# Late experts' weights from two DMA queues: every second item issued by ScalarE

### What is the reference?

```python
D_MODEL, N_GROUPS, EXPERTS_PER_GROUP, TOP_K, D_EXPERT = 2048, 4, 8, 2, 512
...
    def expert_block(args):
        xb, e = args
        return (jax.nn.silu(xb @ w_gate[e]) * (xb @ w_up[e])) @ w_down[e]
...
    y = y_pad[dest] * w_sorted[:, None].astype(h.dtype)
    out = jax.ops.segment_sum(y, tok_sorted, num_segments=n_tok)
```

### What was edited?

The second gate item and the second up item of experts 5 to 31 are issued by ScalarE, each behind the copy of the gate or up sums of the expert before. SP keeps the first gate item and the first up item. The last group of four experts is unrolled for ScalarE, so that the last expert issues nothing. Bytes, slots and TensorE's order stay as they are.

```diff
-            def load_late(e, used):
-                for at in range(2 * EI):
+            def load_late(e, used, items=range(2 * EI)):
+                for at in items:
 
                     sp.wait_ge(q["chunk_used"], used + (at + 1))
                     item(e, at)
...
                 with sp.Fori(FULL + 1, NE) as e:
-                    load_late(e, e * (2 * EI) + ((FULL + 1) * ECH - (FULL + 1) * 2 * EI))
+                    load_late(e, e * (2 * EI) + ((FULL + 1) * ECH - (FULL + 1) * 2 * EI), range(0, 2 * EI, 2))
...
-            def late(i, ple=False):
+            def next_item(e, at):
+
+                src, dst = expert_chunk(core, w, at // EI, at % EI, e + 1, at)
+                act.dma_start(dst, src).then_inc(landed[at], 16)
+
+            def late(i, ple=False, final=False):
 
                 for q4 in range(4):
                     e = i * 4 + q4
+                    more = not (final and q4 == 3)
                     used = e * (2 * EI) + ((FULL + 1) * ECH - FULL * 2 * EI)
                     act.wait_ge(q["chunk_used"], used + EI)
                     nc.scalar.activation(gu[:, 0, :], ps[:, GATE, :], ACT.Copy).then_inc(q["gu_copied"], 1)
+                    if more:
+                        next_item(e, EI - 1)
                     act.wait_ge(q["gate_folded"], e + 1)
...
                     act.wait_ge(q["chunk_used"], used + 2 * EI)
                     nc.scalar.activation(gu[:, 1, :], ps[:, UP, :], ACT.Copy).then_inc(q["gu_copied"], 1)
+                    if more:
+                        next_item(e, 2 * EI - 1)
...
-                with act.Fori(FULL // 4 + 1, groups) as i:
+                with act.Fori(FULL // 4 + 1, groups - 1) as i:
                     late(i)
+                late(groups - 1, final=True)
```

### What did one profiled run look like?

How to read it: one execution, slowest core, us unless ns; L and a number is a source line. 1 busy time by engine, 2 the same in 40 slices (tenths; PEclk the granted TensorE clock), 3 DMA queues, 4 the chain that set the end, 5 groups by cost and what they waited for, 6 DMA issues and landing times.

```text
span 1475.5 us, 25135 instructions
## 1 busy us (share of the span) xinstructions
PE 1352.8 (92%) x10754; PEld 822.6 (56%) x10755; DVE 476.6 (32%) x1201; ACT 254.9 (17%) x601; POOL 53.2 (4%) x85
## 2 busy tenths in 40 slices
PE   9999999999999899798788888788888899999996
PEld 7899999988897344243333333333333444444442
DVE  3667665676686113011111001010100022222226
ACT  2212221313212221121101111011011111111114
POOL 1000000200050000000000000000000000000003
PEclk9999999999999989999989899998998799999998
DMA  9566334489795999999999999999999999999992
GB/s 353 209 192 244 143 144 144 179 311 359 273 401 223 428 397 427 429 421 417 427 430 428 428 429 428 429 428 430 428 428 430 424 423 413 427 426 428 427 426 84
DMA packets 66509, 527.86 MB, mean 358 GB/s; under 512 B 6223, under 2 KB 28887, under 8 KB 31335
## 3 DMA queue, kind: packets, MB, share of 16 engines
q1 hardware_dynamic: 64176, 524.41, 86.6%
q10 hardware_dynamic: 2248, 2.21, 0.4%
HBM read 512.33 MB, written 14.26 MB: 357 GB/s over the span
## 4 chain that ended last, share of the span: by engine, by line
PE 35%; DMA 34%; DVE 2%; issue 1%; POOL 1%; ACT 0%; DVEq 0%; ACTq 0%; POOLq 0%
DMA raw<-in_w_up 28%; PE ps L2240 8%; PE ps L2553 7%; PE ps L2609 6%; PE ps L2564 3%; DMA raw<-in_w_down_cuts 3%; PE ps L291 3%; PE ps L1453 2%; DMA more<-in_w_up 1%; DMA more<-in_w_down 1%; PE ps L1584 1%; PE ps L2215 1%; PE ps L2253 1%; PE ps L2605 1%; PE ps L2264 1%
## 5 line engine op out<-in xcount | busy, mean ns | idle before, releaser
L2240 PE MATMUL ps<-raw,xT 128*32 128x512 f32 x1488 | 200.9, 672 | 88.7 <-DMA raw<-in_w_up 59.7
L1468 DVE TENSOR_TENSOR xT<-ps,ffn_gain 128x512 f32<-128x512 f32 x33 | 22.8, 692 | 489.9 <-PE ps L2215 489.9
L2240 PEld LDWEIGHTS ps<-raw,xT 128*32 128x32 f32 x1488 | 43.1, 115 | 211.6 <-DMA raw<-in_w_up 86.5
L182 PE MATMUL ps<-mixT_hT,raw 128*128 128x264 f32 x608 | 137.7, 387 | 0.8 <-DVE more L602 0.5
L291 PE MATMUL ps<-mixT_hT,raw 128*128 128x132 f32 x960 | 127.8, 279 | 2.5 <-PEq L1047 1.7
L182 PEld LDWEIGHTS ps<-mixT_hT,raw 128*128 128x128 f32 x608 | 114.6, 190 | 21.5 <-ACT mixT_hT L522 1.0
L2609 PE MATMUL ps<-more,space 128*128 128x512 f32 x256 | 123.4, 611 | 0.0
L291 PEld LDWEIGHTS ps<-mixT_hT,raw 128*128 128x128 f32 x960 | 116.1, 190 | 7.8 <-issue 6.2
L1453 PE MATMUL ps<-x_res,mine 128*32 128x512 f32 (+1 forms) x792 | 109.3, 670 | 0.3 <-DVE mine L1918 0.3
L2253 PEld LDWEIGHTS ps<-fold,mixT_hT 128*128 128x128 f32 x512 | 69.2, 210 | 47.3 <-issue 38.1
L2791 DVE TENSOR_TENSOR x_res<-ps,x_res 128x512 f32<-128x512 f32 x51 | 35.3, 692 | 158.3 <-PE ps L2609 151.2
(11 more groups left out here) (447 smaller groups left out, 1357.4 us busy)
## 6 DMA issues: line engine op xcount, KB each, us to landing
raw<-in_w_gate SPq DMA_DIRECT2D x62, 2048.0 KB, 16.4
raw<-in_w_down_cuts SPq DMA_DIRECT2D x40, 2048.0 KB, 15.0
more<-in_w_up SPq DMA_DIRECT2D x32, 2048.0 KB, 15.2
raw<-in_w_up SPq DMA_DIRECT2D x31, 2048.0 KB, 16.5
raw<-in_mix_chunks SPq DMA_DIRECT2D x59, 1024.0 KB, 6.2
more<-in_w_down_cuts SPq DMA_DIRECT2D x15, 2048.0 KB, 15.8
more<-in_w_down SPq DMA_DIRECT2D x8, 2048.0 KB, 15.7
more<-in_w_gate_cuts SPq DMA_DIRECT2D x8, 2048.0 KB, 19.3
```

Source lines behind the costliest of these rows:

```text
L182: return nc.tensor.matmul(ps[:, j, 0:NT], core.raw[:, q % NCH, k * GW + j * P:k * GW + (j + 1) * P], xT[:, core.groups[g].k0 + c * CK + k, ...
L1468: core.nc.vector.tensor_tensor(rt["xT"].rearrange("p k (i s) -> p k i s", i=EI), core.ps[:, 2, :].rearrange("p (k i s) -> p k i s", k=EK, ...
L2240: last = nc.tensor.matmul(ps[own, (GATE, UP)[m], :], xT[:, k, i * SLOTS:(i + 1) * SLOTS], weights, start=(i == 0 and k < 4), stop=(i == EI ...
```

### How fast was the old version?

| what | value |
|---|---|
| time, median of 3 runs | 1474.16 us (1473.38 to 1476.24) |
| the profiled execution: its time, its span | 1477.2 us, 1475.5 us |
| PE busy | 1352.8 us (92%) |
| ACT busy | 254.9 us (17%) |
| queue q1 (all of SP's loads) | 524.41 MB, 86.6% of the 16 engines' span |
| queue q10 | 2.21 MB, 0.4% |
| chain that ended last | PE 35%, DMA 34%, of it raw<-in_w_up 28% |

### What happened to the run time?

Change in run time: +0.43%.

The kernel took 1480.12 us (median of 20 executions, 1477.26 to 1496.04) against 1475.05 us before on the same chips: ratio 1.0043, 95% interval 1.003 to 1.0057. The ratio goes by all executions: the two medians lie 5.1 us apart (1.0034), the two means 6.3 us (1.0043). The kernel is slower by some 5 to 6 us. The profiled execution took 1480.49 us, span 1478.7; that of before has a span of 1475.5, so the two traces show 3.2 us of the loss.

A forecast was written before the change was run, and what follows sets the result against it. The prediction took the 16 DMA engines, always busy at 428 to 430 GB/s, as the bound. It summed 1474.2 + 0, and perhaps 0.5 us for the turn to the down steps, expecting 1474.5 us, range 1469 to 1482.

The forecast's parts named there:

- no change: Whole kernel: time within 0.2% of before, chance 0.62; expected 1474.5 us.
- the case given 0.23: Whole kernel: slower by over 0.2%, chance 0.23.
- The bytes and the rate: Late experts: no byte is removed; 8.39 MB an expert at 428 GB/s takes 19.6 us, DMA engines always busy.
- The strongest case against the forecast: Late loads, 540 us: two queues taking turns lower the engines to 417 GB/s, costing some 14 us, 1488 us.
- ScalarE's late issue: Late experts: ScalarE issues after its 0.60 us copy; 0.7 us off 16.4 us from issue to landing leaves the engines fed.
- sharing the engines changes the order of landing, not their sum: From the sixth expert on: a second queue before the same engines reorders landings without adding time; 0 us.
- over three slots of four are outstanding on average: Late experts: 16.4 us to land over 4.9 us an item keeps over three of four slots outstanding.
- The windows taken for the sum: Engines at 428 and 430 GB/s from 840 to 880 and 1040 to 1080 us; 417 from 680 to 720.
- The end: Turn from experts to down steps: first down cuts beside ScalarE's last two items may hold up PE; perhaps 0.5 us.

### Why the prediction failed on its likeliest case

Forecast was 1474.5 us with "no change" as the likeliest case (0.62), range 1469 to 1482; measured were 1480.12 us against 1475.05, slower by 0.43% (0.3% to 0.57%). The time lies in the range; the case given 0.23 came true.

**The main cause.** Where the split begins, ScalarE's queue is empty and SP's still holds earlier items. The 16 DMA engines divide themselves evenly between the two queues (50.4% and 49.6% of their time from 600 to 610 us), so ScalarE's items overtake those on SP's that TensorE needs sooner. TensorE then waits, reads several items at once and frees their slots late, and the engines run dry for want of free slots. In the profiled execution of the change this happens in expert 5 alone, the first one split: (428 - 363) / 428 x 20 = 3.0 us of transfers are not made from 620 to 640 us, and they are not made up, because the engines are full behind it (428 GB/s, share 1.01, from 700 to 1140 us); its span is 3.2 us longer. With only experts 5 to 8 split the kernel took 1479.2 us against 1474.98, ratio 1.0025, in every execution over 1477.8. A second, scattered part comes with the last four experts, at the turn to the down steps: with experts 9 to 31 split the ratio was 1.0028, and with 9 to 27, the last four put back on SP's queue as well, 1.0004 (0.9994 to 1.0014). So no cost can be measured in the 19 experts between, and the cost lies at the two ends as far as these intervals tell.

**What was right.** *The bytes and the rate.* In the steady experts the engines move 429 GB/s after as before (428 to 430), and an expert takes 19.58 us against 19.65. The strongest case against the forecast, two queues lowering the rate to 417 GB/s throughout, did not come. In the steady experts the items also land in the order in which TensorE reads them, from expert 6 to 31 of the profiled execution. The Trainium skill says in "DMA: Bandwidth & Descriptors", under "Issuing engines are not separate DMA queues", that transfers of several issuers run on the same 16 engines and interleave, and that more issuers save only issue time; the steady rate agrees. *ScalarE's late issue.* The forecast allowed 0.60 us for the copy ahead of the issue; the trace shows the issue within 0.46 us of the copy's start, not behind its end (for example 631.80 and 631.81 us), and ScalarE's items land 16.8 us (median) after it, SP's 16.1.

**The step that failed: "sharing the engines changes the order of landing, not their sum".** The order decides when slots come free, and so whether there is anything to sum. In expert 5 the four items, in the order of reading, landed at 609.58, 614.47, 619.36 and 624.26 us before, and at 618.90, 604.71, 623.76 and 614.34 after. TensorE waited 12.87 us in one piece instead of three waits of 3.96, 1.37 and 2.97. Its first new request came at 622.80 us instead of 613.34, and from 620 to 625 us the engines moved 167 GB/s. That over three slots of four are outstanding on average said nothing of this: four items in flight that land together are four slots full at once. The same page of the Trainium skill, under "Queues, rings and completion order", says that an engine goes round between the queues that have work, a packet at a time; the equal shares agree with it. Here this sharing undid, at the start of the split, the order that one queue had kept.

**The rows that should have warned.** Before the change an item landed 16.4 us after its issue in the median, and the forecast used this median; the longest, 27.8 us, is up 0 of expert 5 itself, the first expert to be split, because SP's queue held the two first items of the down weights (cuts) and other items ahead of it. The windows taken for the sum began at 680 us, where TensorE has slack (32.4 us of work in 40). The split begins at 588 us, and from 620 to 660 TensorE is busy 20.00 of 20 us, with the engines full beside it.

**The end was seen and priced wrongly.** The forecast said that TensorE might be held up by part of an item at the turn to the down steps and that the engines would stay the bound behind it, at 0.5 us. But with only experts 28 to 31 split, an execution of 1484.79 us began its down steps 8.44 us later than the kernel with 9 to 27 split, and its span was 8.6 us longer. Of the ten kernels profiled each took 325.6 to 328.6 us from the first down step to the end, so a late start is a late end. The chain that ended last runs through TensorE's down steps there (in the change's trace from 1152.38 to 1365.35 us, before it waits for a cut), so the engines are not the only bound. The kernel before had itself begun its down steps at 1149.82 us, 3.8 us later than the one with 9 to 27 split, so not all of the 8.44 us is the split's.

**Theories that fell.** That an overtaking costs only where TensorE has no slack: with the two cuts issued behind expert 18's items, an overtaking at expert 19, where TensorE has 33 us of work in 40, also left it waiting 13.58 us and the engines at 374 GB/s from 900 to 920 us. That the two down cuts ahead in SP's queue are the cause: in that same kernel the dip at 620 us stayed (320 GB/s from 620 to 640), and it took 1485.27 us against 1475.79. With all items in one queue the same move of the cuts cost nothing (0.9992). That the loss sits in expert 5: with it back on SP's queue the loss stayed (1.0024), and with it alone split it was there too (1.0027).

**What stays open.** The parts nearly add up, 1.0025 with experts 5 to 8, 1.0004 with 9 to 27 and 1.0011 with 28 to 31 split, against 1.0043 for all; but the last (0.9999 to 1.0022) is not clear of zero by itself, and it is less than the 0.24% that lie between the kernels with 9 to 31 split (1.0028) and with 9 to 27 (1.0004), though within what the intervals allow. That lateness from the 19 steady experts is made good in the last four, once these come on one queue, was not excluded. Why a split that begins at expert 9 overtook nothing in the two kernels that were profiled with it (with 9 to 31 and with 9 to 27 split), while one begun at 5, 6 or 28 did, is not known. Why some executions lose nearly 10 us at the last turn and others nothing was not settled; one such execution was profiled (1484.79 us, with 28 to 31 split), and the slow ones of the change, up to 1496.04 us, were not.

### What carries over to other kernels?

One queue in the order of use is a schedule. Here, with the transfer engines already full, a second queue added no rate (429 against 428 to 430 GB/s), and where it began it took the order away, because each queue got its half whatever was needed first. Before moving transfers, look at the stretch where the change begins and at the one where its stage ends. Ask what still stands ahead in the old queue while the new one is empty, which item lands first, and whether anything behind it has room to make good what is lost. A profile of the steady middle says nothing of the two ends.

### What did the runs show of the hardware?

- Two queues with work get equal shares of the engines: 50.4% and 49.6% from 600 to 610 us, and 49.3% and 51.2% from 1000 to 1040 us. What stood ahead in one of them did not change the shares: gate 0 of expert 5, behind two cuts on SP's queue, landed 31.1 us after its issue, and gate 1, issued 1.6 us later on the other queue, after 15.2 us.
- TensorE's granted clock fell behind waits. From 610 to 620 us of the changed kernel, where TensorE had almost nothing to do, it was 0.50, the lower level of 1.2 GHz. With the last four experts split, in the execution of 1484.79 us, a read of 16 matmuls took 3.64 us in expert 31, right behind a wait (clock 0.50 from 1134 to 1138 us), against 1.92 us at 1075.75 us (clock 1.00 from 1075 to 1078). A late item was thus also read more slowly; but the kernel before has such slow reads too (3.43 us at 609.71).
